# Layer B's projection weights in chunks of 1 MB, keys and values in one pass of four banks

## The chip, the cores and the metric

The kernel runs on one core of a Trainium2 chip. The metric is the device time of one execution in microseconds (us), as the median of several. Engines: TensorE (PE in the profile, its weight loads PEld), VectorE (DVE), ScalarE (ACT), GpSimd (POOL) and SyncE (SP). Sixteen DMA engines move data between HBM and SBUF.

## The reference

One inference step of a two-layer encoder, for a prompt of 512 rows (four tiles of 128) and a sample of 64 rows (one tile), all in float32 with rows of D = 1024. Layer A is latent attention, layer B is banded attention with 16 heads of 64. Each is followed by a channel mixer that picks 128 of 16384 experts for each row and reads a row of `u` and a row of `v`, 4 KB each, for every pick:

```
x = x + g_m * attention(h)                      # layer A, then layer B
h = modulate(x, norm_ffn_w, sh_f, sc_f)
idx, g = 16 experts for each of 8 heads, from the best of two lists of 128 sub-keys
a = gelu(einsum('nd,nhkd->nhk', h, u[idx]))
x = x + g_f * einsum('nhk,nhkd->nd', g * a, v[idx])
```

Between the layers the shared keys and values of layer B are made once from `x`, and layer B's queries from its own normed `x`:

```
kv = modulate(x, kv_norm_w, shift, scale) @ w_kv      # (T, 1024) @ (1024, 2048)
k, v = rmsnorm(kv[:, :1024] by head), kv[:, 1024:]
q = rmsnorm((modulate(x, norm_mix_w[1], ..) @ w_q) by head)   # (T, 1024) @ (1024, 1024)
```

## The kernel before

The work is cut into ten units, one for each tile and layer: units 0 to 4 are layer A (the sample's tile first), 5 to 9 layer B. The main part of the kernel is a pipeline of stages. In stage `s` TensorE adds up the expert rows (`v`) of unit `s - 1`, VectorE forms the dot products with the expert rows (`u`) of unit `s`, and between these the engines do the selection of experts of unit `s + 1`, the attention of unit `s + 2` and, in stages 3 to 7, the middle of tile `s - 3`: keys, values and queries of layer B.

**Gathers.** POOL alone issues the gathers of expert rows, each 128 rows of 4 KB (512 KB), one of `u` (L2082, `gather_u`) and one of `v` (L2102, `gather_v`) in turn where both units have 128 rows. For `u` there are five slots in units 1 to 7; a gather waits for the dot product that last read its slot. For `v` there are eight slots; a gather waits for TensorE's addition that last read its slot (`values_added`). POOL works strictly in order, so a `u` gather that waits holds up the `v` gathers behind it.

**The order inside a stage** is written by hand. TensorE goes through 32 steps `m`; each adds four gathered row sets, two for the sample (L1025, `add_values`), and then pulls pieces of the other work from generators: `pull(between, n)` takes `n` pieces of `middle`. VectorE forms 128 dot products, one per step `e` (L1903; 64 for the sample's unit, two steps each), and pulls the norms of the middle at `e` = 24, 47, 51, 63 and 66. Four steps `e` go with one step `m`.

**The middle.** SP loads the weights in 24 chunks (`middle` in its block; every load is issued from the helper at L410) through a ring of four slots of 4 KB per partition: eight chunks of the key half of `w_kv`, eight of the value half, eight of `w_q`, each 128 rows of 4 KB. TensorE multiplies each into two banks of 512 (L1044) and frees the slot (`mid_chunks`): keys into banks 0 and 1, values into 2 and 3, queries into 0 and 1 again, once the keys are normed (`bk_normed`). At `m` = 7 it turns the normed rows (L659), at `m` = 8 to 13 it takes four chunks each, at `m` = 14 it turns the normed keys (L1050), at `m` = 16 the normed queries (L1055). The attention of the stage starts at `m` = 18.

ScalarE squares the keys (L1497), waits for their sums, takes the root (L1500), then copies the values (L1503), squares the queries (L1511) and copies the turned keys and queries (L1521, L1525). VectorE (`head_norm`) sums the squares (L1965, at `e` = 47 for the keys), then takes the reciprocal and scales (L1968, L1970, L1975, at `e` = 51 for the keys). SP then stores keys and values (`bk_stored`, `bv_stored`).

## Time and profile before

| | |
|---|---|
| Median of three runs | 3886.45 us (3882.27 to 3890.38) |
| Profiled execution: its time, its span | 3884.61 us, 3882.8 us |
| PE, DVE, POOL, ACT busy (share of the span) | 67%, 60%, 58%, 14% |
| DMA moved | 1465.61 MB, 377 GB/s in the mean |
| Loads of `w_kv` and of `w_q` | 80 and 40, 512 KB each |
| Gathers of expert rows | 2304, 512 KB each |
| Mean granted TensorE clock | 0.83 |

Busy is the time in which an engine executes. The share of DMA is that of its sixteen engines. An engine's line in a row is the line of the kernel that recorded the instruction; `[idle before <-releaser]` is the engine's idle time just before it and what ended that.

### The profile page before, as it was taken

The numbers are of one execution on the slowest core, as the hardware profiler recorded it, in microseconds if no ns is written. First come the engines' busy times: TensorE is split into PE (matmuls) and PEld (weight loads), VectorE is DVE, ScalarE is ACT, GpSimd is POOL, SyncE is SP. The second block draws the span as 40 slices with busy tenths as digits, with TensorE's granted clock in tenths as the row PEclk, the third lists the DMA queues.
The fourth block names the chain that finished last, engine by engine and source line by source line (L and its number), as shares of the span: only waits on it lengthen the run. The fifth ranks groups of instructions, "written<-read, shape, count | busy, mean of one in ns | idle before, by whom it ended". The sixth has DMA issues, their size and how long they took to land.

```text
span 3882.8 us, 31956 instructions
## 1 busy us (share of the span) xinstructions
PE 2583.6 (67%) x9777; PEld 966.2 (25%) x9777; DVE 2331.2 (60%) x5876; ACT 525.3 (14%) x1288; POOL 2248.9 (58%) x2374
## 2 busy tenths in 40 slices
PE   6778773666555564756456666765747787777799
PEld 2334441232222111312122232232214211111122
DVE  2227778796676557655764566786577567744410
ACT  2234420111110101110102011111102100000000
POOL 1100435656666746665665566456665677777765
PEclk9889876887777777678677878877877999999999
DMA  8944888999999999999999999999999999999999
GB/s 338 320 149 165 286 278 291 392 340 393 406 397 400 416 414 403 391 413 416 412 400 357 411 392 411 411 394 403 415 412 403 404 415 416 416 415 415 415 404 371
DMA packets 461801, 1465.61 MB, mean 377 GB/s; under 512 B 53648, under 2 KB 116160, under 8 KB 460960
## 3 DMA queue, kind: packets, MB, share of 16 engines
q0 software_dynamic: 347792, 1268.25, 83.0%
q1 hardware_dynamic: 88256, 183.26, 12.6%
q10 hardware_dynamic: 25584, 12.06, 1.1%
q8 instruction: 80, 1.31, 0.1%
q14 instruction: 89, 0.73, 0.0%
HBM read 1441.89 MB, written 23.06 MB: 377 GB/s over the span
## 4 chain that ended last, share of the span: by engine, by line
DMA 38%; POOL 20%; PE 16%; DVE 14%; issue 10%; ACT 1%; SPq 1%; ACTq 0%; DVEq 0%; POOLq 0%
DMA A<-in_uv,A 36%; POOL A L2102 10%; POOL A L2082 10%; PE P L1025 8%; DVE A L1903 7%; PE P L739 1%; PE P L676 1%; PE P L933 1%; PE P L758 1%; PE P L967 1%; DVE A L1789 1%; SPq L410 1%; DVE A L1792 1%; DVE A L1791 1%; DMA A<-in_w_oA 1%
## 5 line engine op out<-in xcount | busy, mean ns | idle before, releaser
L1025 PE MATMUL P<-A 128*32 128x512 f32 x4608 | 1310.6, 805 | 995.6 <-DMA A<-in_uv,A 971.5
L1903 DVE CUSTOM_DVE_ANT_0 A<-P,A 128x1024 f32<-128x1024 f32 x1052 | 1280.5, 1223 | 992.6 <-DMA A<-in_uv,A 984.3
L2082 POOL DMA_INDIRECT A<-in_uv,A x1152 | 1107.8, 962 | 715.5 <-DVE A L1903 463.1
L2102 POOL DMA_INDIRECT A<-in_uv,A x1152 | 1095.6, 951 | 551.7 <-issue 309.1
L1025 PEld LDWEIGHTS P<-A 128*32 128x32 f32 x4608 | 268.7, 132 | 1840.9 <-issue 1425.2
L1044 PE MATMUL P<-A 128*128 128x512 f32 (+1 forms) x480 | 231.0, 620 | 24.7 <-DMA A<-in_w_kv 14.5
L893 PE MATMUL P<-A 128*128 128x128 f32 (+2 forms) x832 | 152.6, 318 | 79.1 <-DVE A L1752 78.4
L933 PE MATMUL P<-A 128*128 128x512 f32 (+1 forms) x320 | 164.4, 654 | 12.8 <-DMA A<-in_w_oA 6.6
L909 PE MATMUL P<-A 128*64 128x128 f32 (+2 forms) x832 | 134.2, 297 | 33.0 <-ACT A L1388 32.5
L893 PEld LDWEIGHTS P<-A 128*128 128x128 f32 (+2 forms) x832 | 121.0, 212 | 118.0 <-DVE A L1752 87.5
L1903 DVE CUSTOM_DVE_ANT_0 A<-A 128x1024 f32<-128x1024 f32 x100 | 121.3, 1223 | 43.3 <-DMA A<-in_uv,A 42.3
L2110 POOL DMA_DIRECT2D A<-in_ada_w x28 | 21.3, 763 | 203.6 <-PE P L676 159.4
L1396 ACT COPY A<-P 128x128 f32<-128x128 f32 (+3 forms) x160 | 62.8, 392 | 534.1 <-PE P L893 533.2
L967 PE MATMUL P<-A 128*128 128x512 f32 x288 | 131.9, 612 | 0.0
L1044 PEld LDWEIGHTS P<-A 128*128 128x128 f32 (+1 forms) x480 | 82.2, 184 | 183.7 <-issue 108.4
L880 PE MATMUL P<-A 64*128 64x128 f32 (+6 forms) x320 | 104.1, 418 | 8.4 <-DMA A<-qA_scratch 4.4
L909 PEld LDWEIGHTS P<-A 128*64 128x64 f32 (+1 forms) x832 | 93.4, 151 | 61.9 <-issue 46.5
L1903 DVE DVE_READ_ACCUMULATOR2_ANT A<- 128x1 f32 x1152 | 94.8, 82 | 0.0
L1198 ACT ACTIVATE A<-P,modT,gain 128x128 f32<-128x128 f32 (+1 forms) x176 | 60.4, 469 | 239.0 <-PE P L659 239.0
L1472 ACT ACTIVATE A<-A 128x128 f32<-128x128 f32 (+1 forms) x10 | 3.0, 299 | 585.5 <-DVE A L1903 585.4
L933 PEld LDWEIGHTS P<-A 128*128 128x128 f32 (+1 forms) x320 | 56.3, 190 | 103.3 <-issue 101.8
L676 PE MATMUL P<-A,cs 128*32 128x512 f32 x448 | 60.3, 663 | 30.4 <-DMA A<-in_ada_w 30.4
(192 smaller groups left out, 2227.1 us busy)
## 6 DMA issues: line engine op xcount, KB each, us to landing
A<-in_ada_w POOLq DMA_DIRECT2D x28, 2048.0 KB, 11.1
A<-in_w_kv SPq DMA_DIRECT2D x80, 512.0 KB, 8.3
A<-in_uv,A POOLq DMA_INDIRECT x2304, 9.8
A<-in_w_oA SPq DMA_DIRECT2D x40, 512.0 KB, 7.3
A<-in_w_q SPq DMA_DIRECT2D x40, 512.0 KB, 8.0
A<-in_w_oB SPq DMA_DIRECT2D x40, 512.0 KB, 8.4
A<-in_p_w_q SPq DMA_DIRECT2D x2, 4096.0 KB, 15.9
A<-in_p_w_q SPq DMA_DIRECT2D x8, 512.0 KB, 4.6
```

The costliest lines, as they stand in the source:

```text
L676: ins = pe.matmul(P[32 * q:32 * q + 32, mods_bank(g), :], csT[:, c, :], slot[:, q, ADA_BLOCK * (c % 2):ADA_BLOCK * (c % 2 + 1)], start=(c ...
L880: ins = pe.matmul(P[0:r, n % 2, 0 if layer == 0 else kept:nk], lhs, rhs, start=True, stop=not masked, skip_group_check=True)
L893: ins = pe.matmul(P[0:size, 2, b * 128:b * 128 + r], probs[m % 2][0:r, b * 128:b * 128 + size], turner[m % 2][0:r, 0:r], start=True, stop= ...
L909: ins = pe.matmul(P[p0:p0 + 64, 3, 0:r], rows, probT[m % 2][0:size, b, 0:r], start=(b == 0), stop=(b == len(bl) - 1), skip_group_check=True)
L933: ins = pe.matmul(P[0:r, out_bank(u) + b, :], oT[:, c, 0:r], rows[:, 512 * b:512 * b + 512], start=(c == 0), stop=(c == C - 1), skip_group ...
L967: ins = pe.matmul(P[:, b, :], hT[:, c, :], w_pq[:, c, 512 * b:512 * b + 512], start=(c == 0), stop=(c == C - 1))
L1025: ins = pe.matmul(Y[32 * j:32 * j + 32, b, :], spread[:, w:w + STRIDE], row[:, 512 * b:512 * b + 512], start=(m == 0), stop=(m == STRIDE - ...
L1044: ins = pe.matmul(P[0:r, bank + b, :], h[:, c, 0:r], mid_ring[n % 4][:, 512 * b:512 * b + 512], start=(c == 0), stop=(c == C - 1), skip_gr ...
L1396: ins = act.copy(probT[m % 2][:, 0:full, 0:r], src[:, 0:full, 0:r])
L1903: dve.tensor_tensor_reduce(u_slot[b], row, u_slot[b], 1.0, 0.0, ALU.mult, ALU.add, dots[u % 2][:, j:j + 1]).then_inc(sem("dots_done"), 1)
L2082: pool.indirect_dma_start(u_slot[b], None, table, bass.IndirectOffsetOnAxis(ap=expert[u % 2][:, j:j + 1], axis=0)).then_inc(sem(u_gathered ...
L2102: pool.indirect_dma_start(row, None, table, bass.IndirectOffsetOnAxis(ap=expertT[u % 3][:, n:n + 1], axis=0)).then_inc(sem(name), 16)
```

## The change

Keys and values are multiplied together: each of eight chunks now holds whole rows of `w_kv`, 128 rows of 8 KB (1 MB), and goes to four banks (0 and 1 the keys, 2 and 3 the values). `w_q` comes in four chunks of 1 MB, which hold two of each partition's eight rows side by side, 8 KB in one piece. There are twelve chunks per middle in place of 24, in a ring of two slots of 8 KB per partition. TensorE takes two of them at `m` = 8, 9, 10, 11 (keys and values), none at 12, two at 13 and 14 (queries), and turns keys and queries at `m` = 15 and 17. The normed keys move to another place in SBUF, the normed queries to the slot of `w_o[0]`. VectorE's program and its steps stay as they are. ScalarE's squares of the keys wait for the eighth chunk of the new count.

```diff
--- before.py
+++ after.py
@@ -61,6 +61,7 @@
 EXPERTS = PH * TOPK
 COLS = [EXPERTS] * PT + [EXPERTS // 2]
 FIRST = 4
+WIDE_CHUNKS = 12
 STRIP = 512
 WIDE, NARROW = 4, 4
 CANDIDATES = WIDE * TOPK + (TOPK - WIDE) * NARROW
@@ -187,7 +188,8 @@
 
         mid_ring = [A[:, at:at + D] for at in (22560, 23584, 24608, 28448)]
         vst = w_o[1]
-        kn_b, qn_b = A[:, 26144:27168], A[:, 27168:28192]
+        wide_ring = [A[:, at:at + 2 * D] for at in (22560, 24608)]
+        kn_b, qn_b = A[:, 26656:27680], w_o[0]
         h_kv, h_q = oT, hT
         kTst, qTst = oT, hT
 
@@ -562,7 +564,7 @@
 
             def middle(i):
 
-                t, n0 = ORDER[i], 3 * C * i
+                t, n0 = ORDER[i], WIDE_CHUNKS * i
                 r = ROWS[t]
                 sp.wait_ge(sem("out_chunks"), C * (TILES + i))
                 if i:
@@ -570,12 +572,14 @@
                     sp.wait_ge(sem("bv_stored"), 16 * i)
                 if turns_kept(i):
                     sp.wait_ge(sem("kB_stored"), 16 * turns_kept(i))
-                for x, (w, lo) in enumerate((("w_kv", 0), ("w_kv", D), ("w_q", 0))):
-                    for c in range(C):
-                        n = n0 + C * x + c
-                        if n - n0 >= 4:
-                            sp.wait_ge(sem("mid_chunks"), n - 3)
-                        load(mid_ring[n % 4], a[w][:, lo:lo + D].rearrange("(p c) n -> p c n", c=C)[:, c, :], f"mid{n % 4}_loaded")
+                for x in range(WIDE_CHUNKS):
+                    n = n0 + x
+                    if x >= 2:
+                        sp.wait_ge(sem("mid_chunks"), n - 1)
+                    if x < C:
+                        load(wide_ring[n % 2], a["w_kv"].rearrange("(p c) n -> p c n", c=C)[:, x, :], f"mid{n % 2}_loaded")
+                    else:
+                        load(wide_ring[n % 2], a["w_q"].rearrange("(p x c) n -> p x (c n)", x=C // 2, c=2)[:, x - C, :], f"mid{n % 2}_loaded")
                 dk, dv = (o["bk_p"][rows_of(t), :], o["bv_p"][rows_of(t), :]) if t < PT else (o["bk_s"][PAST - DEC:, :], o["bv_s"][PAST - DEC:, :])
                 sp.wait_ge(sem("bk_normed"), i + 1)
                 load(dk, kn_b[0:r, :], "bk_stored")
@@ -584,7 +588,7 @@
                 if t < PT - 1:
                     sp.wait_ge(sem("bkT_copied"), i + 1)
                     load(kB_dram[:, :, rows_of(t)].rearrange("g p n -> p g n"), kTst, "kB_stored")
-                sp.wait_ge(sem("mid_chunks"), n0 + 3 * C)
+                sp.wait_ge(sem("mid_chunks"), n0 + WIDE_CHUNKS)
 
             projections_stored(3)
             sp.wait_ge(sem("ada_used"), 7)
@@ -1028,23 +1032,29 @@
 
             def middle(i):
 
-                t, n0 = ORDER[i], 3 * C * i
+                t, n0 = ORDER[i], WIDE_CHUNKS * i
                 r = ROWS[t]
                 pe.wait_ge(sem("scores_copied"), i + MIDDLE + 2)
                 turn_norm("mid", t)
                 yield
                 pe.wait_ge(sem("hT_ready"), norm_at["mid", t] + 1)
-                for x, (name, h, bank) in enumerate((("bk", h_kv, 0), ("bv", h_kv, 2), ("bq", h_q, 0))):
-                    if name == "bq":
+                for x in range(WIDE_CHUNKS):
+                    n = n0 + x
+                    if x == C:
                         pe.wait_ge(sem("bk_normed"), i + 1)
-                    for c in range(C):
-                        n = n0 + C * x + c
-                        pe.wait_ge(sem(f"mid{n % 4}_loaded"), 16 * (C // 4 + n // 4 + 1))
-                        for b in range(2):
-                            ins = pe.matmul(P[0:r, bank + b, :], h[:, c, 0:r], mid_ring[n % 4][:, 512 * b:512 * b + 512],
-                                            start=(c == 0), stop=(c == C - 1), skip_group_check=True)
-                        ins.then_inc(sem("mid_chunks"), 1)
-                        yield
+                    pe.wait_ge(sem(f"mid{n % 2}_loaded"), 16 * (C // 4 + n // 2 + 1))
+                    if x < C:
+                        for b in range(4):
+                            ins = pe.matmul(P[0:r, b, :], h_kv[:, x, 0:r], wide_ring[n % 2][:, 512 * b:512 * b + 512],
+                                            start=(x == 0), stop=(x == C - 1), skip_group_check=True)
+                    else:
+                        for c in (2 * (x - C), 2 * (x - C) + 1):
+                            for b in range(2):
+                                at = D * (c % 2) + 512 * b
+                                ins = pe.matmul(P[0:r, b, :], h_q[:, c, 0:r], wide_ring[n % 2][:, at:at + 512],
+                                                start=(c == 0), stop=(c == C - 1), skip_group_check=True)
+                    ins.then_inc(sem("mid_chunks"), 1)
+                    yield
                 pe.wait_ge(sem("bv_copied"), i + 1)
                 for c in range(C):
                     ins = pe.transpose(P[:, 2 + c // 4, (c % 4) * 128:(c % 4) * 128 + r], kn_b[0:r, c * 128:(c + 1) * 128], ident[0:r, 0:r])
@@ -1091,10 +1101,10 @@
                             turn_experts(0, 1)
                         if 8 <= m < 14 if stage == 1 else 1 <= m < 7:
                             pull(ready)
-                        if m in (7, 14, 16):
+                        if m in (7, 15, 17):
                             pull(between)
-                        elif 8 <= m < 14:
-                            pull(between, 4)
+                        elif m in (8, 9, 10, 11, 13, 14):
+                            pull(between, 2)
                         pull(heads, pulls(stage, m))
                 for left in (ready, between, heads):
                     for _ in left:
@@ -1492,13 +1502,12 @@
             def middle_keys(i):
 
                 r = ROWS[ORDER[i]]
-                act.wait_ge(sem("mid_chunks"), 3 * C * i + C)
+                act.wait_ge(sem("mid_chunks"), WIDE_CHUNKS * i + C)
                 for b in range(2):
                     ins = act.activation(xn[0:r, 512 * b:512 * b + 512], P[0:r, b, :], ACT.Square)
                 ins.then_inc(sem("bk_squared"), 1)
                 act.wait_ge(sem("bk_squares_summed"), i + 1)
                 act.activation(stat[0:r, 48:64], stat[0:r, 32:48], ACT.Sqrt, scale=1.0 / BD, bias=eps[0:r, :]).then_inc(sem("bk_rms"), 1)
-                act.wait_ge(sem("mid_chunks"), 3 * C * i + 2 * C)
                 for b in range(2):
                     ins = act.copy(vst[0:r, 512 * b:512 * b + 512], P[0:r, 2 + b, :])
                 ins.then_inc(sem("bv_copied"), 1)
@@ -1506,7 +1515,7 @@
             def middle_query_squares(i):
 
                 r = ROWS[ORDER[i]]
-                act.wait_ge(sem("mid_chunks"), 3 * C * i + 3 * C)
+                act.wait_ge(sem("mid_chunks"), WIDE_CHUNKS * (i + 1))
                 for b in range(2):
                     ins = act.activation(xn[0:r, 512 * b:512 * b + 512], P[0:r, b, :], ACT.Square)
                 ins.then_inc(sem("bq_squared"), 1)
```

## Rows read from the trace of the kernel before

**Rows 1.** The page: GB/s in forty equal slices; queues with packets, MB, share.

```profile
GB/s 338 320 149 165 286 278 291 392 340 393 406 397 400 416 414 403 391 413 416 412 400 357 411 392 411 411 394 403 415 412 403 404 415 416 416 415 415 415 404 371
...
q0 software_dynamic: 347792, 1268.25, 83.0%
q1 hardware_dynamic: 88256, 183.26, 12.6%
```

**Rows 2.** The page: the chain that ended last by line; a costliest group.

```profile
DMA A<-in_uv,A 36%; POOL A L2102 10%; POOL A L2082 10%; PE P L1025 8%; DVE A L1903 7%; PE P L739 1%; PE P L676 1%; PE P L933 1%; PE P L758 1%; PE P L967 1%; DVE A L1789 1%; SPq L410 1%; DVE A L1792 1%; DVE A L1791 1%; DMA A<-in_w_oA 1%
...
L1903 DVE CUSTOM_DVE_ANT_0 A<-P,A 128x1024 f32<-128x1024 f32 x1052 | 1280.5, 1223 | 992.6 <-DMA A<-in_uv,A 984.3
```

**Rows 3.** Windows: stretch, length, busy per engine, PE clock, DMA share, GB/s.

```profile
1348.00:1364.00 16.00, 4.42 (x24) 1.65 (x24) 4.36 (x14) 5.70 (x18) 6.31 (x8) 0.73 1.01 426
1380.00:1460.00 80.00, 59.65 (x179) 15.34 (x176) 42.17 (x116) 2.44 (x5) 42.16 (x45) 0.86 1.03 417
1755.00:1850.00 95.00, 62.27 (x200) 21.27 (x199) 52.82 (x148) 9.24 (x23) 51.51 (x55) 0.87 1.03 417
2125.00:2200.00 75.00, 60.03 (x197) 20.46 (x192) 33.28 (x111) 5.39 (x13) 35.79 (x39) 0.94 1.02 412
2430.00:2500.00 70.00, 59.82 (x144) 20.13 (x144) 44.98 (x130) 4.77 (x12) 32.83 (x36) 0.93 1.02 411
2765.00:2850.00 85.00, 59.50 (x186) 20.23 (x176) 45.04 (x121) 3.55 (x7) 45.04 (x49) 0.88 1.03 417
3100.00:3700.00 600.00, 453.22 (x1017) 91.48 (x1016) 353.28 (x745) 8.68 (x15) 449.68 (x478) 0.99 1.03 415
```

**Rows 4.** Timeline of POOL, second middle: start, us, instruction, idle before.

```profile
1801.13 0.94 POOL L2102 DMA_INDIRECT A<-in_uv,A  x1 [0.30 <-issue]
```

**Rows 5.** Timeline of TensorE, second middle: one chunk of 512 KB.

```profile
1811.97 1.98 PE L1044 MATMUL P<-A 128*128 128x512 f32 x4 [0.48 <-DMA A<-in_w_kv]
```

**Rows 6.** Timeline of VectorE and ScalarE in the first three middles.

```profile
1415.43 1.21 DVE L1965 TENSOR_REDUCE stat<-A 64x16 f32<-64x1024 f32 x1
...
1431.70 1.06 ACT L1503 COPY A<-P 64x512 f32<-64x512 f32 x2 [14.72 <-PE P L1044]
...
1799.74 1.21 DVE L1965 TENSOR_REDUCE stat<-A 128x16 f32<-128x1024 f32 x1
...
1813.99 1.07 ACT L1503 COPY A<-P 128x512 f32<-128x512 f32 x2 [12.69 <-PE P L1044]
...
1816.75 0.25 DVE L1968 RECIPROCAL stat<-stat 128x16 f32<-128x16 f32 x1
...
1818.35 1.24 DVE L1975 TENSOR_TENSOR A<-A,rows_r 128x1024 f32<-128x1024 f32 x1
...
2159.33 1.21 DVE L1965 TENSOR_REDUCE stat<-A 128x16 f32<-128x1024 f32 x1
...
2171.16 1.07 ACT L1503 COPY A<-P 128x512 f32<-128x512 f32 x2 [10.27 <-PE P L1044]
```

**Rows 7.** Timeline of POOL, a pause near 2050 us.

```profile
2048.44 0.94 POOL L2102 DMA_INDIRECT A<-in_uv,A  x1 [0.30 <-issue]
2059.15 1.62 POOL L2102 DMA_INDIRECT A<-in_uv,A  x1 [9.78 <-PE P L1025]
```

**Rows 8.** Windows over that pause and behind it.

```profile
2048.00:2056.00 8.00, 0.51 (x4) 0.20 (x8) 4.72 (x8) 0.00 (x0) 1.07 (x2) 0.50 1.03 417
2056.00:2074.00 18.00, 7.38 (x48) 2.32 (x44) 5.11 (x10) 2.90 (x8) 11.49 (x12) 0.69 0.75 268
```

**Rows 9.** Timeline of TensorE behind the second middle.

```profile
1875.51 1.97 PE L1055 MATMUL P<-ident,A 128*128 128x128 f32 x8
...
1897.13 0.79 PE L880 MATMUL P<-A 64*128 64x128 f32 x2
```

**Rows 10.** The page, DMA issues: count, KB each, median us to landing.

```profile
A<-in_w_kv SPq DMA_DIRECT2D x80, 512.0 KB, 8.3
```

**Rows 11.** Who waited for SP's loads at L410: us, times.

```profile
  PE P L1044: 24.3, 40
```

## The prediction

> **What bounds the kernel.** I read the page's forty slices and its table of queues first. From about 1260 us to 3750 us the rate of DMA stays between 357 and 416 GB/s, mostly above 390, and the queue of POOL's indirect gathers alone holds 83.0% of the 16 engines' span against 12.6% for SP's queue [rows 1]. The chain that ended last says the same: 36% of it is waiting for a gathered row to land, and the two lines that issue gathers come next with 10% each [rows 2]. So the floor of a stage is its bytes over the rate at which DMA moves them, and an engine matters only if it leaves DMA with nothing to do.
>
> Next I asked whether DMA is already full where the change acts. The windows over the five stretches in which layer B's keys, values and queries are multiplied show 411 to 417 GB/s with a DMA share of 1.02 to 1.03; 600 us of nothing but gathers, late in the kernel, show 415 at 1.03 [rows 3]. The reader is to see that the middle loads take nothing from the rate: they are 24 x 512 KB = 12.6 MB per stage, 30.2 us of DMA at 417 GB/s, and cost their bytes and no more.
>
> The third view is the order of POOL's issues. POOL issues one gather in 0.94 us and 0.30 us between two, so 1.24 us each [rows 4]; a gather moves 524,288 bytes, 1.26 us at 415 GB/s. POOL is hardly faster than DMA. What DMA loses in a hole is not given back.
>
> **The change, part by part.**
>
> *Bytes, matmuls, chunks.* The five stages still load 62.9 MB (60 x 1 MB in place of 120 x 512 KB), and TensorE still runs 48 x 5 = 240 matmuls of 128x512. 60 DMA issues go from SP, which has nothing else due in these stages. The number of bytes per step m (one m is one thirty-second of a stage) is the same too, two chunks of 1 MB for four of 512 KB, in six steps. Cost 0; what hides it is nothing but equality.
>
> *The rows of 8 KB.* A longer row may move faster. The stretch in which 4 MB came in rows of 32 KB ran at 426 GB/s against 411 to 417 in the stretches with 4 KB rows [rows 3]. Bounds: no gain, and all 62.9 MB at 426 where 416 was had, 151.2 - 147.7 = 3.5 us. 8 KB is nearer to 4 KB than to 32 KB; I take -2 us.
>
> *The share of the queue.* Chunks of 512 KB came to TensorE 2.5 us apart (1.98 us of matmuls and 0.48 us of waiting) [rows 5], that is 211 GB/s, half of what DMA moves. So while both queues have work they get about half each, packet for packet. With packets of 8 KB SP's share would be two thirds while a chunk is in flight: chunks of 1 MB would come 3.8 us apart, inside the 4.0 us of their matmuls, and gathers would come later by the same bytes. The total does not move. 0 us.
>
> *Keys and values end together.* This is the part that has a price. VectorE's program is not changed: it reduces the squares of the keys at its 47th of 128 steps, that is at m = 11. Before, the keys were done two steps m earlier, and it waited for nothing. Now the keys are complete only when the fourth bank is, at the end of m = 11, when before the values were complete. I read that time from the start of ScalarE's copies of the values, add 1.07 us for the squares, and subtract the start of the reduction [rows 6]: 1431.70 + 1.06 - 1415.43 = 17.3 us in the first of the five stages, 1813.99 + 1.07 - 1799.74 = 15.3 us in the second, 2171.16 + 1.07 - 2159.33 = 12.9 us in the third; the other two lie between. In each stage VectorE will stand still for about 15 us.
>
> Who waits for it: the ring of gathered u rows has five slots, and POOL issues the next u gather only after the dot product that frees one. Behind that gather stand, in POOL's order, the v gathers. In the second stage POOL's last issue that needs no further dot product is the one at 1801.13 [rows 4]. The next becomes possible after the wait (1815.1), the reduction (1.21 [rows 6]) and one dot product (1.22 [rows 2]), at 1817.6: a gap of 16.5 us, or the stall plus 1.2. The five gaps are 14 to 18.5 us.
>
> What covers it. Once in this trace POOL was silent for 10.7 us, from 2048.44 to 2059.15 [rows 7]. DMA went on at 417 GB/s until 2056 [rows 8]: gathers in flight fill about 8.5 us. In the middle there are more bytes behind them. Two chunks of 1 MB are in flight when the stall begins (5.0 us), and as TensorE uses them up, at about 1810 and 1815, SP loads the first two of the queries (another 5.0 us). 8.5 + 5.0 + 5.0 = 18.5 us from the last issue, against gaps of 14 to 18.5 us plus some 2.5 us until the first new row moves. Uncovered: (18.5 + 2.5 - 18.5) = 2.5 us in the worst stage, about 0.5 us in the second, none in the third; about 4 us for all five. Then the refill: from 2056 to 2074 the rate was 268 GB/s [rows 8], 18 x (1 - 268/415) = 6.4 us lost, of which some 4 us is the hole itself and 2.2 us the thin queue afterwards. I give each stage none to all of the 2.2 us, 0 to 11, and take 3 us, near the low end, because the new gathers meet a queue that is not empty. Together +7 us, with 0 and +15 as bounds while both query chunks come in time.
>
> *The wait for the normed keys* moves to m = 13, after two steps' additions. VectorE must do five dot products (some 6 us) after the reduction, and then the scaling, which took 1816.75 to 1819.59 before [rows 6]: 1816.3 + 6 + 3, about 1825 in the second stage. TensorE's rows for m = 13 can only be gathered after 1817.6, four of each kind at 1.24 us, and land about 1829. So the wait is hidden by the missing rows; if they were not, the additions of m = 14, and the four v slots that these free, would stand behind it. 0 us.
>
> *Turns at 15 and 17.* One step m later, near 10 us. The last turn began at 1875.51 and the first product of the next attention at 1897.13 [rows 9]; 21.6 us less 10 leaves 9 for 1.97 us of turns and 1.05 us of copies. SP's loads for attention start as much later and land in some 8 us, as the chunks do [rows 10]. 0 us. The buffers that move (normed keys and queries) meet nobody: their next writers wait for the scores.
>
> **The sum**: 3884.6 - 2 + 7 = 3889.6 us against the profiled execution (span 3882.8, and 1.8 around it). The median of the three runs is 1.8 us above that execution, 3886.45; I predict 3890. A change below 0.2% (7.8 us) can't be told from none with this kernel, whose three runs span 8 us.
>
> **Rivals.**
>
> *The cover fails.* The ring has only two slots. If TensorE reaches the last two chunks later than I say, the query chunks start when the hole is already there. Without their 5.0 us each gap of 14 to 18.5 us, plus 2.5, stands against 13.5: 3 to 7.5 us uncovered, 27 us for five, and 3886.45 - 2 + 27 = 3911 us. It decides from the point where the first query chunk is issued more than 13.5 us after POOL's last gather. For it: in the fourth stretch DMA was down to 411 before [rows 3], so less lies queued there. Against: in the second stage I see that issue 9 us after. With the whole refill of 11 us it would be 3922.
>
> *Fewer transfers shorten the path.* TensorE's matmuls waited 24.3 us in 40 places for chunks, which take 8.3 us to land [rows 10, 11]. If that lay on the path and half as many transfers halve it, the time falls by 12 us, to 3874. Against: while it waited, DMA ran at 417. The Trainium skill, "DMA: Bandwidth & Descriptors", section "Rules for kernel authors", asks for 1 MiB or more per DMA, and its section on the anatomy of one DMA fits 2.0 us fixed plus bytes over 436 GB/s (for transfers issued by GpSimd); as an estimate by that, 60 transfers fewer would be 120 us and the time 3766. The trace does not show that fixed part paid here: 417 GB/s with the transfers, 415 without.
>
> *The change moves nothing but noise*: the stall is there, fully covered, and the time is 3885. I count this with the forecast, since no run could tell the two apart.
>
> **Chances.** Forecast with its near cases, 3879 to 3894: 0.50. The cover fails, 3895 and up: 0.32. Shorter path, below 3879: 0.18. Faster by over 0.2%: 0.18; within: 0.50; slower: 0.32. The range: the low end takes 12 us of saved waits and 4 us of scatter of the runs, 3870; the high end the uncovered holes of the first rival and the scatter, 3915. The forecast's own range is 3879 to 3894.
>
> **What would show it.** VectorE's reduction of the key squares waits 13 to 17 us for ScalarE in each of the five stages; if it waits under 5, the middle step is wrong. POOL is silent for 14 to 18 us there. The rate of DMA in windows of 2 us stays above 400 in the gap if I am right, and falls below 300 if the first rival is. The page's queue table has 60 loads of 1024 KB. The five stretches show 415 to 420 GB/s. The prediction is wrong if a hole opens, or if the stages outside the middle shift by themselves, which none of these rows can exclude.

## Result and the profile after

| | before | after |
|---|---|---|
| median of 8 runs each, same chip, us | 3885.49 | 3903.15 |
| lowest and highest, us | 3880.92 to 3890.38 | 3898.85 to 3911.05 |
| after over before | | 1.0049, 95% interval 1.0038 to 1.006 |
| span of the profiled execution, us | 3882.8 | 3898.6 |

The kernel became slower by 17.7 us by the medians (0.45%; the ratio of the table says 0.49%), which is more than the 0.2% that can be told from no change. The forecast of 3890 was 13 us too low; the time lies inside the range (3870 to 3915) and in the case that was given 0.32.

The page after: the rate in forty slices, two queues, the chain by line (its first entries) and the loads that changed (count, KB each, median us to landing). It answers to [rows 1, 2, 10].

```profile
GB/s 333 322 151 166 309 267 308 388 342 401 402 403 402 415 400 402 403 411 404 412 410 363 400 380 411 348 387 399 414 409 412 396 415 415 415 415 415 416 401 374
...
q0 software_dynamic: 347792, 1268.25, 82.8%
q1 hardware_dynamic: 79616, 183.26, 12.4%
...
DMA A<-in_uv,A 31%; POOL A L2091 9%; POOL A L2111 9%; PE P L1029 9%; DVE A L1912 7%; PE P L1048 2%; DMA A<-in_w_kv 2%; PE P L743 1%; PE P L937 1%; PE P L680 1%; PE P L762 1%; PE P L897 1%; PE P L971 1%; PE P L1054 1%; DVE A L1798 1%
...
A<-in_w_kv SPq DMA_DIRECT2D x40, 1024.0 KB, 8.6
...
A<-in_w_q SPq DMA_DIRECT2D x20, 1024.0 KB, 7.9
```

The bytes of both queues are those of before. SP's queue carries them in 8,640 packets fewer. One slice fell far, the 26th, from 411 to 348 GB/s; at 97.5 us a slice it is 2437 to 2534 us, in the fourth of the five middles. In the chain, TensorE's key and value matmuls (L1048) and the wait for their load now stand with 2% each, where before neither was listed, and the wait for gathers has 31% in place of 36%.

The windows over the five stretches and the stretch of gathers alone, as in [rows 3] (stretch, length, busy per engine, TensorE's granted clock, DMA share, GB/s):

```profile
1380.00:1460.00 80.00, 50.31 (x168) 13.42 (x166) 41.86 (x118) 2.33 (x5) 40.83 (x44) 0.81 1.00 398
1755.00:1850.00 95.00, 67.22 (x206) 24.07 (x199) 52.68 (x154) 3.06 (x8) 52.20 (x56) 0.81 1.01 404
2125.00:2200.00 75.00, 56.38 (x182) 20.48 (x181) 33.55 (x112) 2.35 (x5) 36.05 (x39) 0.86 1.01 402
2430.00:2500.00 70.00, 44.88 (x105) 16.05 (x106) 36.52 (x102) 2.35 (x5) 26.64 (x29) 0.81 0.88 337
2765.00:2850.00 85.00, 52.49 (x184) 18.42 (x184) 48.81 (x140) 8.05 (x21) 46.47 (x50) 0.80 1.02 411
3100.00:3700.00 600.00, 453.73 (x1024) 92.29 (x1023) 352.11 (x744) 10.88 (x18) 452.60 (x480) 0.99 1.03 415
```

Gathers alone still move 415 GB/s. The first three and the fifth stretch give 6 to 19 GB/s less than before; the fourth gives 337 where it gave 411 [rows 3]: 70 x (411 - 337)/415 = 12.5 us of DMA in one stretch. The others, by the same sum, are 3.7, 3.0, 1.8 and 1.2 us. The stretches move a little against the work, so these sums are rough (together 22 us, where the profiled spans differ by 15.8), but the order is plain: the largest part of the loss sits in the fourth middle.

VectorE's reductions of the key squares in the five middles (start and length in us, the instruction, and in brackets the idle time before it and what ended it):

```profile
1424.44 1.21 DVE L1974 TENSOR_REDUCE stat<-A 64x16 f32<-64x1024 f32 x1 [17.12 <-ACT A L1507]
...
1808.51 1.22 DVE L1974 TENSOR_REDUCE stat<-A 128x16 f32<-128x1024 f32 x1 [15.44 <-ACT A L1507]
...
2170.10 1.22 DVE L1974 TENSOR_REDUCE stat<-A 128x16 f32<-128x1024 f32 x1 [21.65 <-ACT A L1507]
...
2479.49 1.22 DVE L1974 TENSOR_REDUCE stat<-A 128x16 f32<-128x1024 f32 x1 [23.32 <-ACT A L1507]
...
2829.41 1.22 DVE L1974 TENSOR_REDUCE stat<-A 128x16 f32<-128x1024 f32 x1 [14.85 <-ACT A L1507]
```

Every one waits, for ScalarE's squares, which before had long been there [rows 6]. The second and the fourth middle are worth laying side by side. POOL in the second and in the fourth middle (its issue before and its issue behind the silence):

```profile
1794.58 0.94 POOL L2111 DMA_INDIRECT A<-in_uv,A  x1 [0.31 <-issue]
1811.13 0.94 POOL L2091 DMA_INDIRECT A<-in_uv,A  x1 [15.61 <-DVE A L1912]
...
2457.68 0.94 POOL L2111 DMA_INDIRECT A<-in_uv,A  x1 [0.30 <-issue]
2482.11 0.94 POOL L2091 DMA_INDIRECT A<-in_uv,A  x1 [23.50 <-DVE A L1912]
```

And the windows of the two silences and what follows each:

```profile
1796.00:1812.00 16.00, 9.11 (x32) 3.19 (x24) 3.42 (x9) 2.35 (x5) 0.86 (x1) 0.99 1.01 419
1812.00:1822.00 10.00, 3.32 (x16) 0.68 (x16) 9.73 (x24) 0.00 (x0) 6.91 (x9) 0.67 0.89 305
2466.00:2472.00 6.00, 3.34 (x8) 1.15 (x5) 0.00 (x0) 0.00 (x0) 0.00 (x0) 0.87 0.89 371
2472.00:2478.00 6.00, 6.00 (x13) 2.40 (x11) 0.00 (x0) 0.00 (x0) 0.00 (x0) 0.84 0.35 119
2478.00:2508.00 30.00, 14.23 (x37) 4.58 (x38) 27.65 (x78) 2.35 (x5) 16.43 (x18) 0.72 0.85 298
```

In the second middle POOL is silent for 16.5 us, SP issues the first query chunk at 1803.69, 9.1 us after the last gather, and DMA goes on at 419 GB/s; only the refill is thin, 10 x (1 - 305/415) = 2.7 us. In the fourth, POOL is silent for 24.4 us and SP issues the first query chunk at 2474.93, 17.3 us after the last gather. There DMA falls to 119 GB/s and then stays at 298 for 30 us: 6 x (1 - 371/415) + 6 x (1 - 119/415) + 30 x (1 - 298/415) = 0.6 + 4.3 + 8.5 = 13.4 us. The fourth middle also has fewer gathers to draw on: its stage adds up the sample's 64 rows, so POOL issues one `v` gather for two `u` gathers (9 and 18 of them from 2470 to 2530 us), where in the second middle the two kinds take turns. Behind the silence its `u` gathers wait for dot products to free their slots, and its first twelve issues come 1.6 us apart in the mean.

Why the query chunk is late there shows in TensorE's steps of one chunk pair each, first after:

```profile
2429.83 7.13 PE L1048 MATMUL P<-A 128*128 128x512 f32 x16
...
2442.28 8.83 PE L1048 MATMUL P<-A 128*128 128x512 f32 x16 [3.48 <-DMA A<-in_w_kv]
...
2456.17 8.83 PE L1048 MATMUL P<-A 128*128 128x512 f32 x16 [3.21 <-DMA A<-in_w_kv]
...
2469.50 8.83 PE L1048 MATMUL P<-A 128*128 128x512 f32 x16 [2.66 <-DMA A<-in_w_kv]
```

Behind the first, a step of two chunks starts every 12.5, 13.9 and 13.3 us. One slot is busy for half of the 8.83 us of matmuls and then for the 8.6 us of the next landing, and the second slot the same half a step later: 4.4 + 8.6 = 13.0 us is the least that a ring of two allows here (an estimate from the median landing of the page; 12.2 us where the sixteen matmuls take 7.13). Before, the four slots of 512 KB needed 2.0 + 8.3 = 10.3 us for the same bytes [rows 5, 10]. The step was then as long as the gathered rows allowed, and in the fourth middle they allow less than that: before, the keys and values took 45.1 us from the first chunk to the end, after 48.5 (third middle 44.0 and 48.6; in the other three 47.5 to 51.1 before, 47.6 to 50.5 after). In the third and the fourth middle the chunks had been paced by the gathers and are now paced by their own ring.

### The profile page after: what moved, and what is told of

Read it like the earlier page. It is cut to its first block, busy times and chain, and to the rows that moved or that the text cites. A ratio compares the mean times of both kernels' runs of the same rounds, so it can differ in the third digit from the quotient of the medians.

```text
span 3898.6 us, 31896 instructions
## 1 busy us (share of the span) xinstructions
PE 2609.0 (67%) x9777; PEld 984.5 (25%) x9777; DVE 2329.1 (60%) x5876; ACT 526.5 (14%) x1288; POOL 2254.2 (58%) x2374
## 3 DMA queue, kind: packets, MB, share of 16 engines
q1 hardware_dynamic: 79616, 183.26, 12.4%
## 4 chain that ended last, share of the span: by engine, by line
DMA 36%; PE 21%; POOL 18%; DVE 14%; issue 9%; ACT 2%; SPq 1%; ACTq 0%; DVEq 0%; POOLq 0%
DMA A<-in_uv,A 31%; POOL A L2091 9%; POOL A L2111 9%; PE P L1029 9%; DVE A L1912 7%; PE P L1048 2%; DMA A<-in_w_kv 2%; PE P L743 1%; PE P L937 1%; PE P L680 1%; PE P L762 1%; PE P L897 1%; PE P L971 1%; PE P L1054 1%; DVE A L1798 1%
## 5 line engine op out<-in xcount | busy, mean ns | idle before, releaser
L1048 PE MATMUL P<-A 128*128 128x512 f32 (+1 forms) x320 | 166.1, 678 | 41.1 <-DMA A<-in_w_kv 41.1
L937 PE MATMUL P<-A 128*128 128x512 f32 (+1 forms) x320 | 159.6, 636 | 14.0 <-DMA A<-in_w_oA 6.9
L1048 PEld LDWEIGHTS P<-A 128*128 128x128 f32 (+1 forms) x320 | 63.7, 205 | 148.8 <-issue 91.9
L1054 PE MATMUL P<-A 128*128 128x512 f32 (+1 forms) x160 | 81.3, 665 | 16.0 <-DMA A<-in_w_q 16.0
L937 PEld LDWEIGHTS P<-A 128*128 128x128 f32 (+1 forms) x320 | 55.9, 189 | 104.7 <-issue 103.2
## 6 DMA issues: line engine op xcount, KB each, us to landing
A<-in_p_w_q SPq DMA_DIRECT2D x2, 4096.0 KB, 16.3
```

Of the source, the lines that this page charges most:

```text
L937: ins = pe.matmul(P[0:r, out_bank(u) + b, :], oT[:, c, 0:r], rows[:, 512 * b:512 * b + 512], start=(c == 0), stop=(c == C - 1), skip_group ...
L1048: ins = pe.matmul(P[0:r, b, :], h_kv[:, x, 0:r], wide_ring[n % 2][:, 512 * b:512 * b + 512], start=(x == 0), stop=(x == C - 1), skip_group ...
L1054: ins = pe.matmul(P[0:r, b, :], h_q[:, c, 0:r], wide_ring[n % 2][:, at:at + 512], start=(c == 0), stop=(c == C - 1), skip_group_check=True)
```

## The experiments

Each was timed against the kernel before in five rounds, both on one chip. The kernel before measured 3883.31 us beside the first four experiments, 3882.99 beside the next two and the stall in single middles, and 3884.17 beside the one on row length with three slots; a difference in us below is one of medians. The ratios are worked out otherwise, and the two differ by up to 4 us (8 with the short rows); both are given where it matters. Two theories stood against each other. The stall: VectorE's wait for squares that come with the fourth bank. The ring: two slots of 1 MB turn round too slowly.

**The stall alone, on the kernel before.** Its chunks, order and ring are untouched; only ScalarE's squares of the keys wait until the values are done too.

```diff
-                act.wait_ge(sem("mid_chunks"), 3 * C * i + C)
+                act.wait_ge(sem("mid_chunks"), 3 * C * i + 2 * C)
```

> The kernel before, ring of four slots and 512 KB chunks, with one edit: ScalarE squares the keys only when the values are done too, so that VectorE's reduction waits as in the changed kernel. Stall theory: slower than before by 8 to 18 us, 3894 to 3904, with a hole in DMA's rate behind POOL's pause. Turnaround theory: the wait is 13 to 17 us in every middle and covered, 3884 to 3889.

Measured: 3895.91 us (5 runs, 3894.22 to 3903.75), ratio 1.0043, interval 1.003 to 1.0056. The sum of the five waits, in the view of who waited for whom (us, times, longest):

```profile
DVE stat L1965 <- ACT A L1497: 77.5, 5, 16.3
```

So one moved wait costs 12.6 us with no other part of the change in place, with 15.5 us of waiting for each middle in the mean, near what [rows 6] gave. But it isn't the change's wait alone. In the kernel before, the query chunks follow the values at once and need the keys normed; with the keys normed late TensorE stands too, in all five middles, longest in the fourth:

```profile
2487.79 9.15 PE L1044 MATMUL P<-A 128*128 128x512 f32 x16 [11.34 <-DVE A L1975]
```

The change leaves m = 12 free there and shows no such wait of TensorE's matmuls. The 12.6 us are therefore the price of VectorE's wait and TensorE's together, and not that of VectorE's wait in the change.

**The ring alone, on the kernel before.** Keys, values and queries in the old order, in chunks of 1 MB through two slots; keys and values come as two rows of 4 KB for each partition, queries in rows of 8 KB.

```diff
...
-                        if n - n0 >= 4:
-                            sp.wait_ge(sem("mid_chunks"), n - 3)
-                        load(mid_ring[n % 4], a[w][:, lo:lo + D].rearrange("(p c) n -> p c n", c=C)[:, c, :], f"mid{n % 4}_loaded")
+                    if x >= 2:
+                        sp.wait_ge(sem("mid_chunks"), n - 1)
+                    if x < C:
+                        lo = D * (x // 4)
+                        load(wide_ring[n % 2].rearrange("p (c n) -> p c n", c=2),
+                             a["w_kv"][:, lo:lo + D].rearrange("(p x c) n -> p x c n", x=C // 2, c=2)[:, x % 4, :, :], f"mid{n % 2}_loaded")
+                    else:
+                        load(wide_ring[n % 2], a["w_q"].rearrange("(p x c) n -> p x (c n)", x=C // 2, c=2)[:, x - C, :], f"mid{n % 2}_loaded")
...
```

TensorE's matmuls, the counts that it and ScalarE wait for, and the places of the normed keys and queries follow the new chunks.

> The order of the kernel before (keys, then values, then queries, two banks each, turns at 14 and 16) with chunks of 1 MB in a ring of two slots; keys and values in rows of 4 KB, queries in rows of 8 KB. VectorE waits for nothing. Stall theory: level with before, 3883 to 3889. Turnaround theory: one step m of the middle takes 13 us, the fourth middle is paced by the ring, and the time is 3888 to 3896.

Measured: 3891.68 us (11 runs, 3886.72 to 3897.76), ratio 1.0019, interval 1.0011 to 1.0028. It is slower by 8.4 us, a third to a half of what the change cost. From its page, the landing of the loads (`w_kv` in rows of 4 KB, `w_q` in rows of 8 KB), and TensorE in the fourth middle:

```profile
A<-in_w_kv SPq DMA_DIRECT2D x40, 1024.0 KB, 10.2
...
A<-in_w_q SPq DMA_DIRECT2D x20, 1024.0 KB, 8.3
```

```profile
2439.86 7.13 PE L1053 MATMUL P<-A 128*128 128x512 f32 x16 [1.85 <-ACT A L1207]
...
2453.26 9.68 PE L1053 MATMUL P<-A 128*128 128x512 f32 x16 [4.42 <-DMA A<-in_w_kv]
...
2468.97 8.65 PE L1053 MATMUL P<-A 128*128 128x512 f32 x16 [4.19 <-DMA A<-in_w_kv]
```

A step takes 13.4 and then 15.7 us, with waits of 4 us for the chunk: the ring paces it. It is a slower ring than the change's: a chunk of `w_kv` lands in 10.2 us here and in 8.6 there, so 4.4 + 10.2 = 14.6 us a turn against 13.0, and the cost measured here is not exactly the change's. Where the 8 us of the whole kernel arise is known only in part: its third stretch, 2125 to 2200, gives 391 GB/s where the kernel before gave 412 [rows 3], 75 x (412 - 391)/415 = 3.8 us, and the others are within 6 GB/s of before. The kernels with three slots that are shown below give 400 to 402 in that stretch, so a part of these 3.8 us need not be the ring's. In the fourth no hole opens while keys and values are made (417 GB/s from 2450 to 2510). The wait of the reduction is absent here, and the cost is not.

**VectorE's steps later.** The change, with the reduction of the key squares six of VectorE's steps later and the rest of the middle's steps behind it.

```diff
-                        elif e in (24, 47, 51, 63, 66):
+                        elif e in (24, 53, 57, 65, 68):
```

> The changed kernel with VectorE's steps for the middle moved behind the new end of keys and values: the sum of the key squares from step 47 to 53, the key scaling from 51 to 57, the query steps from 63 and 66 to 65 and 68. Stall theory (VectorE's wait stops POOL's gathers and DMA runs dry): the wait of 15 to 23 us at the reduction falls below 6 us, the fourth middle no longer drops under 380 GB/s, and the time is 3884 to 3890, level with the kernel before. Turnaround theory (two slots of 1 MB give back a slot only after 4.4 us of matmuls and 8.6 us of landing, 13 us per step m, where the fourth middle needs 12.6 us of DMA and had 10.3 us before): TensorE still falls behind in the fourth middle, and only part comes back, 3891 to 3898.

Measured: 3895.32 us (12 runs, 3883.35 to 3901.04), ratio 1.0027, interval 1.0017 to 1.0037. The waits that are left, in the third and the fourth middle:

```profile
2175.05 1.22 DVE L1974 TENSOR_REDUCE stat<-A 128x16 f32<-128x1024 f32 x1 [2.51 <-ACT A L1507]
...
2487.80 1.22 DVE L1974 TENSOR_REDUCE stat<-A 128x16 f32<-128x1024 f32 x1 [6.14 <-ACT A L1507]
```

92.4 us of waiting became 8.7, and 6 to 8 of the 17.7 us came back (12.0 are left by the medians, the ratio went from 1.0049 to 1.0027). What is left is close to what the ring alone cost, 1.0019, but this run doesn't show that it is the ring: with the scaling later, TensorE's first query chunk waits for the normed keys in all five middles, 19.3 us together, and half of that in the fourth:

```profile
2500.09 8.62 PE L1054 MATMUL P<-A 128*128 128x512 f32 x16 [9.89 <-DVE A L1984]
```

The rate of DMA falls there too: 295 GB/s from 2490 to 2500 us. One wait was moved, and a part of it came back on another engine.

**The old row length in the new order.** The change, each slot of 1 MB filled by two transfers of 512 KB in rows of 4 KB, for `w_kv` and likewise for `w_q`.

```diff
-                        load(wide_ring[n % 2], a["w_kv"].rearrange("(p c) n -> p c n", c=C)[:, x, :], f"mid{n % 2}_loaded")
+                        for y in range(2):
+                            load(wide_ring[n % 2][:, D * y:D * y + D], a["w_kv"].rearrange("(p c) n -> p c n", c=C)[:, x, D * y:D * y + D], f"mid{n % 2}_loaded")
...
```

> The changed kernel with each slot of 1 MB filled by two transfers of 512 KB in rows of 4 KB, so 120 transfers again. If the longer rows matter by taking two thirds of DMA from the gathers, a slot now lands later (10 us for 8.6) and the time changes by more than 5 us; which way depends on whether gathers or chunks were short: chunks, and it is slower, 3908 to 3915. Stall and turnaround theories: within 5 us of the changed kernel, 3898 to 3908.

Measured: 3921.25 us (6 runs, 3914.71 to 3965.3), ratio 1.0118, interval 1.0081 to 1.0154. The page's load and the sum of VectorE's waits:

```profile
A<-in_w_kv SPq DMA_DIRECT2D x80, 512.0 KB, 10.2
...
DVE stat L1976 <- ACT A L1509: 112.1, 5, 26.0
```

A whole slot of the change lands in 8.6 us; here half of one takes 10.2 from its issue, with both halves in the queue at once. The waits rise from 92.4 to 112.1 us. The time is above both ranges that were expected (3898 to 3908 and 3908 to 3915). In a ring of two the landing time is the pace, and the rows of 8 KB save about 18 us that the rest of the change would otherwise cost.

**Three slots.** The change with a ring of three slots of 1 MB; the normed keys and queries go to two buffers that are free at that time, and ScalarE copies the turned keys only after the normed ones are stored, since they share a buffer.

```diff
-        wide_ring = [A[:, at:at + 2 * D] for at in (22560, 24608)]
-        kn_b, qn_b = A[:, 26656:27680], w_o[0]
+        wide_ring = [A[:, at:at + 2 * D] for at in (22560, 24608, 26656)]
+        kn_b, qn_b = A[:, 30496:31520], A[:, 32544:33568]
...
-                    if x >= 2:
-                        sp.wait_ge(sem("mid_chunks"), n - 1)
+                    if x >= 3:
+                        sp.wait_ge(sem("mid_chunks"), n - 2)
...
+                act.wait_ge(sem("bk_stored"), 16 * (i + 1))
...
```

> The changed kernel with a ring of three slots of 1 MB (the normed keys and queries move into the places of the normed rows they were made from, and ScalarE waits for the store of the keys before it copies the turned ones). VectorE's steps stay, so its wait for the key squares stays near 15 us. If the cost of the change is two terms, some 8 us of the two slots' turnaround and some 12 us of VectorE's wait: 3891 to 3898. If the turnaround is all of it, since it also makes the wait longer: 3883 to 3888. If only the wait counts: as the changed kernel, 3900 and up.

Measured: 3892.16 us (12 runs, 3881.61 to 3894.21), ratio 1.0017, interval 1.0008 to 1.0025. VectorE's waits:

```profile
DVE stat L1975 <- ACT A L1507: 71.4, 5, 18.0
```

The third slot alone takes back half of the loss by the medians (9.2 us are left) and two thirds by the ratios. TensorE's matmuls of keys and values now wait 0.7 us for their loads in all, where in the change they waited 41.1, and VectorE's waits fall from 92.4 to 71.4 us. The wait is 12.6 us in the third middle, where the prediction had 12.9 and the change 21.7, and 18.0 in the fourth, where the change had 23.3. So the two terms are not two separate things: the ring also sets how long the stall is. The hole in the fourth middle stays, though: 343 GB/s from 2450 to 2510 us, where the change gave 324 and the kernel before 419.

**Three slots and the later steps together.** The two edits above in one kernel.

> Both terms taken away: three slots of 1 MB, and VectorE's key steps at 53 and 57, query steps at 65 and 68. Two terms: level with the kernel before or a little under it for the longer rows, 3880 to 3887. If something else in the change costs (the fourth bank, the moved buffers, the turns at 15 and 17), it stays at 3890 or above.

Measured: 3886.92 us (12 runs, 3880.23 to 3899.54), ratio 1.0007, interval 0.9997 to 1.0016. That is level with the kernel before. The windows over the hole, 2450 to 2510 us, first of the change, then of this kernel:

```profile
2450.00:2510.00 60.00, 37.65 (x91) 12.74 (x89) 32.34 (x90) 2.35 (x5) 22.72 (x25) 0.80 0.85 324
```

```profile
2450.00:2510.00 60.00, 40.90 (x97) 13.70 (x96) 37.02 (x102) 2.35 (x5) 28.77 (x30) 0.78 1.01 408
```

The hole is gone (60 us at 324 are 13 us lost, at 408 one), and VectorE's reduction waits nowhere for the keys' squares. This kernel still has the fourth bank, chunks of 1 MB, the turns at m = 15 and 17 and moved buffers; together these cost at most the upper end of its interval, 6 us. Against the run with the later steps and two slots the third slot is worth 8 us, and TensorE's longest wait for the normed keys falls from 9.9 to 3.3 us with it.

**Row length where the ring does not pace.** The kernel just shown, with each slot filled by two transfers of 512 KB in rows of 4 KB (the same edit as above, over three slots).

> Three slots and the late norms, with each slot filled by two transfers of 512 KB in rows of 4 KB. If the longer rows help only because a slot of the two-slot ring lands sooner (in the two-slot ring short rows cost some 20 us over the changed kernel), they are worth little once the ring is not what is waited for: within 5 us of three slots with long rows, 3882 to 3892. If short rows move fewer bytes per us by themselves, the cost stays, 3900 and up.

Measured: 3886.83 us (12 runs, 3880.15 to 3893.8), ratio 1.0007, interval 0.9994 to 1.0019. The same time as with rows of 8 KB. So the longer rows, and half as many transfers, show no worth of their own here; a gain of the predicted 2 us would be too small to see in intervals that are 7 to 10 us wide.

**The stall in one middle, and in the other four.** The kernel before, with ScalarE's later wait only in the fourth middle, and only in the others.

```diff
-                act.wait_ge(sem("mid_chunks"), 3 * C * i + C)
+                act.wait_ge(sem("mid_chunks"), 3 * C * i + (2 * C if i == 3 else C))
```

```diff
-                act.wait_ge(sem("mid_chunks"), 3 * C * i + C)
+                act.wait_ge(sem("mid_chunks"), 3 * C * i + (2 * C if i != 3 else C))
```

> The kernel before, with ScalarE's squares of the keys held back to the end of the values in the fourth middle alone, where the rows to be added are the sample's 64 and few v gathers are in flight. If the wait costs only where less is queued: nearly all of the 12 to 17 us of the wait in all five, 3892 to 3900. If each middle pays its part: 3 us, 3884 to 3889.

> The kernel before, with the squares of the keys held back in the other four middles. If the wait costs only where less is queued: level with before, 3881 to 3887, although VectorE stands still for 13 to 17 us four times. If each middle pays its part: 8 to 14 us, 3891 to 3897.

Measured: the fourth alone 3891.64 us (12 runs, 3882.54 to 3897.1), ratio 1.0022, interval 1.0012 to 1.0032; the other four together 3887.4 us (12 runs, 3882.26 to 3894.18), ratio 1.001, interval 1.0001 to 1.0019. The waits were 15.8 us once and 60.4 us in four. One wait of 15.8 us in the fourth middle costs about 8.5 us, four of 15.1 us elsewhere about 4 us together. The windows over the fourth middle, of the kernel before and of the one with that single wait:

```profile
2450.00:2510.00 60.00, 44.70 (x116) 15.30 (x116) 38.57 (x106) 3.55 (x7) 26.58 (x29) 0.93 1.03 419
```

```profile
2450.00:2510.00 60.00, 40.86 (x100) 14.27 (x98) 32.51 (x89) 3.44 (x7) 22.47 (x24) 0.86 0.93 354
```

60 x (419 - 354)/415 = 9.4 us of DMA lost, in a kernel that still has four slots. One wait costs 4.7 to 12.4 us in the fourth stage by the interval, and 0.1 to 1.8 us each on average in the others: about eight times as much by the middle values, at least two and a half times by the ends. Two things go into this. TensorE's wait for the normed keys comes with the edit, 11.3 us in the fourth middle and 0.9 to 9.0 in the others. And the cover is thinner there: SP issues the first query chunk 8.0 us after POOL's last gather, at 2469.49, and the rate falls all the same while VectorE still waits (until 2475.8) and POOL is silent (until 2478.4):

```profile
2460.00:2470.00 10.00, 6.13 (x14) 1.94 (x15) 0.00 (x1) 0.00 (x0) 1.88 (x2) 0.66 1.03 419
2470.00:2480.00 10.00, 6.44 (x19) 2.10 (x17) 4.11 (x12) 2.35 (x5) 0.94 (x1) 1.00 0.75 278
```

## Why the prediction was right or wrong

| | ratio | 95% interval |
|---|---|---|
| the change | 1.0049 | 1.0038 to 1.006 |
| stall alone | 1.0043 | 1.003 to 1.0056 |
| stall in the fourth middle | 1.0022 | 1.0012 to 1.0032 |
| stall in the other four | 1.001 | 1.0001 to 1.0019 |
| two slots alone | 1.0019 | 1.0011 to 1.0028 |
| change, later steps | 1.0027 | 1.0017 to 1.0037 |
| change, three slots | 1.0017 | 1.0008 to 1.0025 |
| change, three slots, later steps | 1.0007 | 0.9997 to 1.0016 |
| the same with rows of 4 KB | 1.0007 | 0.9994 to 1.0019 |
| change, rows of 4 KB | 1.0118 | 1.0081 to 1.0154 |

*Right.* The mechanism of the middle step was there in all five stages: VectorE waits at its key reduction, POOL falls silent behind the next u gather, and DMA lives on what is queued. In the first, second and fifth middle the wait was 17.1, 15.4 and 14.9 us against 17.3, 15.3 and "between". The silence of the second was 16.5 us as worked out, the first query chunk came 9.1 us after the last gather as worked out, and DMA ran at 419 GB/s through it. Bytes, matmuls and the rate of the gathers did not change. The wait for the normed keys was rightly put at nothing: in the change TensorE's matmuls show none. It is near, however: with VectorE's steps six later it comes to 9.9 us in the fourth middle. The later turns are seen nowhere among the larger waits, and the kernel with three slots and later steps keeps them at no cost that can be told. Two slips of the prediction change nothing: 21.6 less 10 leaves 11.6 us (about 9 is what remains after the turns and copies), and between steps 47 and 51 lie four dot products, not five.

*The wait in the third and fourth middle was mis-sized*: "12.9 us in the third" and "the other two lie between", measured 21.7 and 23.3. The subtraction took the end of the values from the kernel before. That end belonged to four slots; with two it comes later after the first chunk, in the third middle 48.6 us after the first chunk in place of 44.0 and in the fourth 48.5 in place of 45.1. VectorE also comes to its step sooner after the first chunk, at 28.1 and 26.3 us in place of 32.2 and 29.9. For the third that is 4.6 + 4.1 = 8.7 us on top of 12.9, which gives 21.6. For the fourth the old trace gives 2478.10 + 1.07 - 2462.92 = 16.3 us, between the others as the prediction had it, and 3.4 + 3.6 = 7.0 us on top give 23.3. With a third slot the wait of the third middle is back at 12.6 us and that of the fourth at 18.0, so the ring is what the subtraction missed. Why it also brings VectorE sooner to its step was not followed up.

*The step that failed by this is the zero under "bytes, matmuls, chunks".* The number of bytes per step m is equal, but a ring is not a flow: what was 10.3 us of turn-round became 13.0. The prediction had both durations, 8.3 us to land [rows 10] and 3.96 us of matmuls for 1 MB [rows 5], and didn't add them. Their sum, 12.3 us, beside the length of a step m in each middle (44.0/4 = 11.0 us in the third, 45.1/4 = 11.3 in the fourth, 11.9 to 12.8 in the others) would have shown the third and fourth stages paced by the ring. Two slots against three is worth 8 us with the later steps (3895.32 against 3886.92) and about as much or more without; two slots in the old order cost 8.4 us, with slower landings.

*The cover* ("8.5 + 5.0 + 5.0 = 18.5 us") held in the second middle and failed in the fourth, by exactly the condition that the first rival named: the first query chunk more than 13.5 us after the last gather, measured 17.3. But the forecast took one stage's moment of the first query chunk, the second's, for all five. The rival took all five as failing, 27 us; what happened is one stage of 13.4 us and small losses elsewhere. That is why the time came out between the two, 3903; it lies in the stated range because the upper end had room for five failing stages, not because the forecast's own sum was near. The limit of 13.5 us does not hold by itself: with the stall on the old ring the chunk came after 8.0 us, and the fourth middle still fell to 278 GB/s. The fourth was the fragile one even then (8.5 us of 12.5), in part through TensorE's own wait. What the rows and the code could have told is that only one `v` gather goes with two `u` gathers there. The 411 GB/s that the prediction named as a sign is a weak one: the third stretch had 412 and no such hole, and before the change the rate from 2450 to 2510 us was 419.

*The refill* was set at 3 us in all with 0 to 11 as bounds. The second middle alone lost 2.7 us in 10 us at 305 GB/s, and the four stages other than the fourth lost 1.2 to 3.7 each in their stretches. If all of that was the refill, it is near the upper bound; what the ring has in it was not separated. In the second middle, at least, two weight chunks in the queue did not save the refill.

*The rows of 8 KB* were put at -2 us for a higher rate. No run shows one: with the stall and the ring out of the way, 4 KB and 8 KB give 3886.83 and 3886.92, though 2 us could not be told there. What they do is what the paragraph on the share of the queue said, SP's transfers land sooner; its price of 0 was right for the total and wrong for the ring, where 8.6 in place of 10.2 us is worth 18 us. The Trainium skill, "DMA: Bandwidth & Descriptors", section "Queues, rings and completion order", has the engines take turns between queues packet by packet; the landings of 8.6 and 10.2 us for 1 MB of `w_kv` in rows of 8 and of 4 KB, both with two slots, agree with it in direction. The second rival, 12 us less through fewer transfers, is refuted by the same pair of kernels, which differ by 60 transfers and not in time, within intervals of 7 to 10 us. The estimate of 3766 us, which the prediction took from the anatomy of one DMA in the Trainium skill, "DMA: Bandwidth & Descriptors", is not borne out: nothing like 120 us shows, in a kernel where other transfers run beside these all the time.

*Open.* Whether three slots with later steps hide a last loss of some 3 us can't be told, since its interval holds 1. Where the two slots alone lose the half of their 8 us that is not in the third middle was not located. What VectorE's wait costs without TensorE's wait for the normed keys was not measured: the stall on the kernel before has both, and later steps take away the one and bring the other. And the fourth middle's fragility is put down to its fewer gathers at that place; no run changed their number.

## What to carry to other kernels

When chunks are merged into larger ones in the same space, add up a slot's landing and use and compare it with the time of a step in the fastest stage, not the typical one; equal bytes per step say nothing of it. When two results are made to end together, look for the engine whose written-out order expects the earlier one, and move its step with it; then look who waits for that step in turn. A stall that DMA covers in one stage can be bare in another: check the cover stage by stage, from the last transfer issued before the stall to the first behind it, and count how many transfers that stage has.

## What the runs showed of the hardware

- With two queues busy at about 415 GB/s together and two slots, 1 MB of `w_kv` in rows of 4 KB landed in 10.2 us (two slots alone) and in rows of 8 KB in 8.6 us (the change). `w_q` isn't to be compared with it: with all rows at 4 KB its 512 KB landed in 8.2 us where those of `w_kv` took 10.2. Where the ring does not pace, the time was the same with both lengths.
- After a hole DMA does not come back at once: 305 GB/s for 10 us in the second middle, 298 for 30 us in the fourth, while POOL issued gathers again every 1.24 us at best, which is DMA's own pace for them, and every 1.6 us behind the hole of the fourth, where it waited for slots.
- Behind waits of about 3 us TensorE's clock was lower. In the fourth middle of the kernel after, the sixteen matmuls of a step took 7.13 us without a wait ahead of them and 8.83 us behind each of 3.48, 3.21 and 2.66 us. The windows over the first, over the wait, and over the two parts of the second (the clock is the last but two):

```profile
2429.83:2436.96 7.13, 7.13 (x20) 3.02 (x20) 6.64 (x19) 0.00 (x0) 4.36 (x5) 1.00 0.96 367
...
2438.80:2442.28 3.48, 0.00 (x1) 0.00 (x0) 0.55 (x2) 0.00 (x0) 2.82 (x3) 1.00 1.02 401
...
2442.28:2444.50 2.22, 2.22 (x4) 1.14 (x5) 0.00 (x0) 0.00 (x0) 0.00 (x0) 0.70 0.98 395
2444.50:2451.11 6.61, 6.61 (x15) 2.46 (x16) 6.18 (x17) 0.00 (x0) 3.33 (x4) 0.84 1.02 417
```

The first runs at 1.00, that is 2.4 GHz; behind the wait the clock is 0.70 and then 0.84, part of the time at 1.2 GHz. Over the five stretches it was 0.86 to 0.94 before [rows 3] and 0.80 to 0.86 after. The waits for chunks are not all of that: with three slots and the later steps, where these waits are gone, it was 0.78 from 2450 to 2510 us. In a ring of two such a wait feeds on itself: the next 16 matmuls take 1.7 us longer, and by half of that, an estimate, the slot comes free 0.85 us later.
